# GpSimd rotates a state-space tile back only when VectorE begins the next tile's steps; products out of the states and the second attention two units later

**Trace summary.** One profiled execution on the slowest core, in us unless ns is written; L12 is line 12 of the kernel. 1 busy time (PEld: TensorE's weight loads), 2 busy tenths in 40 slices (PEclk: granted clock), 3 DMA queues, 4 the chain that ended last, 5 costly groups with the idle time before them and its releaser, 6 DMA issues.

```text
span 2967.5 us, 37386 instructions
## 1 busy us (share of the span) xinstructions
PE 2950.7 (99%) x13302; PEld 2428.2 (82%) x13302; DVE 2013.8 (68%) x2104; ACT 1731.3 (58%) x2454; POOL 494.0 (17%) x422
## 2 busy tenths in 40 slices
PE   9999999999999999999999999999999999999998
PEld 7888888888888888888877778888888888888887
DVE  6767654566667777676789996655566666666666
ACT  6776644547655455555665666544557555555555
POOL 1000110110035233320257660110000000000000
PEclk9999999999999999999999999999999999999999
DMA  8656666756666676666855555666665666666664
GB/s 257 182 160 197 198 201 193 201 184 197 194 194 220 191 224 205 208 221 185 268 186 188 186 177 179 215 208 210 205 203 185 200 195 193 192 192 194 192 191 162
DMA packets 298844, 588.43 MB, mean 198 GB/s; under 512 B 18464, under 2 KB 18480, under 8 KB 298352
## 3 DMA queue, kind: packets, MB, share of 16 engines
q1 hardware_dynamic: 292352, 563.61, 61.3%
q0 software_dynamic: 5952, 22.77, 2.5%
q10 hardware_dynamic: 432, 0.62, 0.1%
HBM read 574.35 MB, written 12.58 MB: 198 GB/s over the span
## 4 chain that ended last, share of the span: by engine, by line
PE 93%; DVE 3%; issue 1%; ACT 1%; DMA 1%; POOL 0%; SPq 0%; DVEq 0%; ACTq 0%; POOLq 0%
PE banks L1729 93%; DVE wlo L1115 1%; DMA raw<-in_w_in 1%; DVE W L1526 0%; ACT whi L610 0%; PE banks L1732 0%; DVE W L1518 0%; DVE banks L1519 0%; DVE banks L1521 0%; ACT L610 0%; ACT G L610 0%; ACT W L610 0%; DVE W L1386 0%; POOL G L516 0%; DVE banks L1520 0%
## 5 line engine op out<-in xcount | busy, mean ns | idle before, releaser
L1115 DVE TENSOR_TENSOR wlo<-raw,whi 128x1024 fp32r<-128x1024 f32 x1047 | 1391.9, 1334 | 863.9 <-ACT whi L610 857.0
L610 ACT ACTIVATE whi<-raw 128x1024 fp32r<-128x1024 f32 (+1 forms) x1049 | 1106.9, 1059 | 1047.5 <-PE banks L1729 937.8
L1729 PE MATMUL banks<-whi,Y 128*128 128x512 f32 x4800 | 1484.4, 389 | 0.3 <-DVE W L1214 0.2
L1729 PEld LDWEIGHTS banks<-whi,Y 128*128 128x128 f32 x4800 | 901.0, 188 | 188.1 <-issue 0.9
L1729 PE MATMUL banks<-wlo,Y 128*128 128x512 f32 x2400 | 933.7, 389 | 0.0
L1729 PE MATMUL banks<-whi,XH 128*128 128x512 f32 x1792 | 706.3, 394 | 7.4 <-DVE wlo L1115 6.9
L1729 PE MATMUL banks<-whi,XL 128*128 128x512 f32 x1792 | 698.1, 390 | 0.0
L1729 PE MATMUL banks<-wlo,XH 128*128 128x512 f32 x1792 | 698.0, 389 | 0.0
L1729 PEld LDWEIGHTS banks<-wlo,Y 128*128 128x128 f32 x2400 | 450.6, 188 | 93.2
L1729 PEld LDWEIGHTS banks<-whi,XH 128*128 128x128 f32 x1792 | 336.5, 188 | 87.0 <-issue 10.6
L1729 PEld LDWEIGHTS banks<-whi,XL 128*128 128x128 f32 x1792 | 336.4, 188 | 71.1
(11 more groups left out here) (256 smaller groups left out, 1187.9 us busy)
## 6 DMA issues: line engine op xcount, KB each, us to landing
raw<-in_w_in SPq DMA_DIRECT2D x383, 512.0 KB, 4.0
raw<-in_w_mlp_up SPq DMA_DIRECT2D x128, 512.0 KB, 3.9
raw<-in_w_mlp_down SPq DMA_DIRECT2D x128, 512.0 KB, 3.8
raw<-in_w_mlp_in SPq DMA_DIRECT2D x128, 512.0 KB, 3.8
raw<-in_w_mlp_out SPq DMA_DIRECT2D x128, 512.0 KB, 3.7
raw<-in_w_branch SPq DMA_DIRECT2D x80, 512.0 KB, 4.6
raw<-in_w_out SPq DMA_DIRECT2D x64, 512.0 KB, 4.3
tables<-G POOLq DMA_DIRECT2D x8, 1024.0 KB, 8.3
```

What stands on the lines that cost most here:

```text
L610: return nc.scalar.activation(out_, in_, f, **kw)
L1115: tt(wlo[:, i % RING, :], raw[:, i % RING, :], whi[:, i % RING, :].bitcast(F32), ALU.subtract)\
L1729: return nc.tensor.matmul(out_, l, r, start=start, stop=stop, **kw)
```

**Old kernel.**

| | before |
|---|---|
| median of 3 runs | 2968.84 us (2968.76 to 2969.53) |
| profiled execution | 2969.18 us, its span 2967.5 us |
| TensorE busy | 2950.7 us (99%) |
| VectorE busy | 2013.8 us (68%) |
| ScalarE busy | 1731.3 us (58%) |
| GpSimd busy | 494.0 us (17%) |
| granted TensorE clock | 0.999 |
| 1500 to 1780 us: first to last of GpSimd's 32 tiles | 1513.7 to 1777.7 us |
| 1580 to 1620 us: TensorE, VectorE, GpSimd busy | 39.07, 39.48, 31.43 us of 40 |
| 1700 to 1740 us: the same | 38.46, 37.08, 27.64 us of 40 |
| 1780 to 1820 us: the same | 40.00, 30.45, 2.88 us of 40 |

**Reference program.**

```python
def s5_mixer(xin, lam_re, lam_im, log_dt, b_re, b_im, c_re, c_im, d, w_glu, b_glu):
    # 64 groups of 16 channels, each drives a 64-dim complex diagonal state
    ...
    bu_re = jnp.einsum('blgh,gph->blgp', u, bb_re)
    bu_im = jnp.einsum('blgh,gph->blgp', u, bb_im)
    ...
    _, _, s_re, s_im = lax.associative_scan(combine, (a_re, a_im, bu_re, bu_im), axis=1)
    y = (jnp.einsum('blgp,ghp->blgh', s_re, c_re) - jnp.einsum('blgp,ghp->blgh', s_im, c_im))
    y = y.reshape(bsz, seq, S5_WIDTH) + d * xin
    g = jax.nn.gelu(y)
    return g * jax.nn.sigmoid(g @ w_glu + b_glu)

def second_block(x, ...):
    h = rmsnorm(x, norm1_g)
    proj = h @ w_in            # this product runs while S5 and the attention are worked off
    ...
```

**Patch.** GpSimd's tile j waits, besides the end of VectorE's scan of tile j, until VectorE has finished the `wlo` that stands just ahead of its steps for tile j + 1. The products out of the states stand at position S5Q + 10i + 15 in place of 13, the additions that read them, the gelu and its split one position later, and the attention's first head at 72 in place of 70.

```diff
-        S5Q, S5D, HQ2, HD2, GQ = 26, 5, 70, 5, 110
+        S5Q, S5D, HQ2, HD2, GQ = 26, 5, 72, 5, 110
+        def s5_place(j):
+            return S5Q + S5D * (j // 2) + 3 + j % 2
...
                     pool.wait_ge(S("s5_r_ready"), j + 1)
+                    if j + 1 < S5_TILES:
+                        pool.wait_ge(lo_done, u0[2, "a"] + s5_place(j + 1) + 1)
                     if j >= NS:
...
-                yield S5Q + 87
+                yield S5Q + 88
                 act.wait_ge(S("s5_y"), 8)
...
-                    yield S5Q + 88 + h
+                    yield S5Q + 89 + h
...
-                        yield S5Q + S5D * (j // 2) + 1
+                        yield S5Q + S5D * (j // 2) + 2
                         skip(j // 4 - 1)
-                    yield S5Q + S5D * (j // 2) + 3 + j % 2
+                    yield s5_place(j)
...
-                yield S5Q + 86
+                yield S5Q + 87
                 skip(7)
...
-                    yield S5Q + 89 + h
+                    yield S5Q + 90 + h
                     dve.wait_ge(S("s5_g_hi"), h + 1)
...
-                    yield S5Q + 2 * S5D * i + 13
+                    yield S5Q + 2 * S5D * i + 15
                     pe.wait_ge(S("s5_state_ready"), 4 * i + 4)
```

**Estimate beforehand.** TensorE was taken to bound the kernel, idle only for VectorE's wlo in this stretch. Of 7 us of stalls 3 to 4 go: 2968.8 - 3.5 = 2965.3 us, range 2961.5 to 2970.5 us.

**Outcome.** Slower: a run takes 0.55% more time than it did.

| | before | after |
|---|---|---|
| median | 2969.13 us (6 runs, 2968.76 to 2969.53 but for one of 11731.36) | 2985.41 us (6 runs, 2982.28 to 2988.66) |
| profiled execution | 2969.18 us, span 2967.5 us | 2986.01 us, span 2984.3 us |
| TensorE idle in the span | 16.8 us | 29.6 us |

The change makes the kernel slower: the ratio of after to before is 1.0055, with a 95% interval of 1.0043 to 1.0067, which is 16.3 us. The forecast was 2965.3 us with 2961.5 to 2970.5 as its range.

The account below looks back on a forecast made before the run.

Parts of the forecast that it names:

- That contention slows both engines, and that the change removes it: From 1500 to 1780 us: tile falls from about 6.6 to 4.3 us, wlo to about 1.35 us, 32 us less VectorE work.
- That some 7 us is the most this stage can give back: From 1500 to 1780 us: TensorE's 5.6 us idle plus 0.1 to 0.2 us hidden per stall cap any gain.
- That the even tile starts one wlo later but ends sooner after its start: Sync queue chain: even tile starts 1.2 us later, ends about 0.9 us sooner after its start; no change.
- That the odd tile is the risk, some 3 us late: Sync queue chain: GpSimd's odd tile ends some 3 us later against the units.
- That the weight loads limit the kernel before in the first pairs: First eight pairs: loads limit, so little gain expected; in the attention half about half of the stalls go.
- That moving products and attention by two units costs nothing: Products and attention: moving them by two units only keeps their waits satisfied.
- The slower side named in the prediction: Late odd tiles hold weight loads back, TensorE loses 0.7 us in each of 14 pairs: 2976 us; slower by over 0.2%: 0.10.

**Why the prediction was wrong.**

The main cause of the measured 16.3 us is that GpSimd's new wait makes the weight loads late. The table load for a tile four later waits in the sync queue until GpSimd has finished with the buffer, and the weight loads stand behind it in program order. Starting GpSimd's work one or more wlo later (wlo is VectorE's subtraction for one unit of weights, whi ScalarE's rounding ahead of it) holds that queue longer: it waited 196 us for GpSimd from 1500 to 1800 us, against 156 us in the kernel before, and ScalarE's wait for weights grew from 45.1 to 79.9 us. The same changed kernel with each table load three units later in the queue took 2967.7 us in place of 2985.4 us, and the queue's wait for GpSimd fell to 1.4 us. Where GpSimd does not have the new wait the same move of the table loads is worth nothing: 2969.5 against 2969.2 us in the kernel before, 2977.6 against 2977.9 us with only the products and the attention moved by two units (the shift). The wait put into the kernel before by itself took 2985.1 us, so it suffices.

Point by point:

- **That contention slows both engines, and that the change removes it: right in kind.** The subtraction into wlo fell from 1740 to 1298 ns on average, GpSimd's product to 1290 ns, VectorE's busy time in the whole run by 33 us, as forecast. GpSimd saved less: a tile was to fall from 6.6 to 4.3 us, and the 41.7 us over 32 tiles are 1.3 us each. The Trainium skill, page "SBUF — State Buffer", section "SBUF: two separate sides", says that VectorE with two SBUF inputs and GpSimd lock a shared port pair, each for its whole instruction, so that the other waits. The trace of the kernel before agrees in kind: GpSimd's products beside VectorE's steps on PSUM took 1.29 us, those beside a wlo up to 2.30 us, and wlo itself took 1.74 us on average, against a median of 1.23 us right after this stretch, where GpSimd is still.
- **That some 7 us is the most this stage can give back: not contradicted.** The best of the kernels, the change with later table loads, took 2967.7 us, 1.5 us under the kernel before, with an interval that holds no change.
- **That the even tile starts one wlo later but ends sooner after its start, so that the chain over the sync queue sees "no change" and little happens in the first eight pairs: this is the step that failed.** Counted from the end of the pair's first wlo, GpSimd had finished the even tile after 8.5 us in the kernel before and after 9.3 to 10.5 us with the change. It started 1.9 us later, not 1.2 us, since the put-off odd tile of the pair before stood in front of it (5.3 us after that wlo in place of 3.4 us). And it did not end sooner after its start in seven of the first eight of these rounds: it took 5.0 us, as before, its last addition 1.72 us beside the next wlo in place of 0.74 us. The first weight load behind it then took 5.8 us to the start of whi in the round at 1614 us, and 3.9 and 3.8 us in the next two; in the kernel before it was 4.1 us at 1615 us. A round runs from one pair of tiles to the next. The first eight took 138.9 us in place of 128.3 us, all fifteen 268.1 us in place of 255.9 us. The prediction put this chain at nothing.
- **That the odd tile is the risk, some 3 us late: too small, and not needed for the loss.** The table load behind it was issued 5.3 us after the end of the next pair's first wlo (1637.17 us), where it was 0.6 us in the kernel before (1623.46 us). But with the odd tiles set free from the wait, and the products and the attention still moved, the kernel took 2985.0 us, 7.1 us more than with that move alone: a late even tile is enough on top of the move. What late odd tiles cost was not separated from the contention that they avoid.
- **That the weight loads limit the kernel before in the first pairs: wrong.** With the queue freed in the kernel before, ScalarE's wait for weights fell from 45.1 to 12.5 us and the time stayed at 2969.5 us. The loads ran in time; TensorE's stalls of 5.6 us came from VectorE's own work.
- **That moving products and attention by two units costs nothing: wrong.** By itself it took 2977.9 us (8.7 us), and 2977.6 us with the queue freed, so this cost does not go through the queue. VectorE, which never waited for the products out of the states, now waits 12.3 us for them, and TensorE 10.2 us for wlo. The same wait of VectorE was 23.8 us in the fastest kernel, the change with later table loads, so waiting there is no price by itself; a cost only where contention leaves VectorE no time to spare fits all the runs. From 1780 to 1850 us TensorE also stands idle 2.6 us where it did not before. The additions now stand one unit ahead of the next pair's steps, where VectorE should be running ahead; that this position is what costs was not isolated from the move of the attention.
- **The slower side named in the prediction, 2976 us by late odd tiles holding back the weight loads: right that the queue and the weight loads carry the cost, wrong that it takes late odd tiles, and too small;** slower had been given one chance in ten.

With the whole change the shift adds nothing that can be measured to the wait (2985.4 against 2985.1 us). VectorE stands idle 39.9 us for whi there, so that it has time for the products; this reason is argued and not shown. Once the queue is free, the wait on GpSimd gains 9.9 us (2977.6 to 2967.7 us), which pays back the 8.3 us that the shift costs. The change with later tables thus sets a gain against a cost of the same size. The wait without the shift, with later tables, was not run, so whether it alone would gain stays open.

**What to carry to other kernels.**

Before you defer work on an engine with idle time, list what waits for the end of that work, the DMA queues' own waits among it; a transfer that waits for a buffer holds everything that stands behind it in its queue, and the engines that starve are not those that you moved. Put such a transfer where its buffer is free by the time the queue gets there: here three places in the order of issue were worth 17.7 us with the change, and nothing in the kernel before, whose loads came in time. A large saving of busy time on an engine (33 us here) is no gain while another loop through the same buffers sets the round; work out the whole round with each part at its new place.

**What the runs showed of the hardware.**

TensorE's granted clock fell twice in this stretch of the changed kernel, each time right after a stall; in the kernel before it was 1.00 in every 10 us from 1500 to 1830 us. In stretches of 2 us: us, then TensorE's busy time and those of the other engines, granted clock, DMA share and GB/s.

```profile
1552.00:1554.00 2.00, 0.29 (x2) 0.00 (x0) 1.97 (x2) 0.06 (x1) 1.92 (x3) 1.00 1.02 339
1554.00:1556.00 2.00, 1.71 (x5) 1.37 (x6) 1.20 (x2) 1.83 (x3) 0.83 (x1) 0.69 0.58 183
1556.00:1558.00 2.00, 2.00 (x7) 1.51 (x6) 1.14 (x2) 1.96 (x3) 0.00 (x0) 0.50 0.96 305
1558.00:1560.00 2.00, 2.00 (x16) 1.22 (x18) 0.35 (x1) 1.89 (x4) 0.00 (x0) 0.96 1.05 325
```

From 1552 to 1554 us TensorE was busy 0.29 us; then the clock was at 0.50, the lower of its two levels (1.2 GHz), for about 3 us, and was full again after. Over 1550 to 1560 us it was 0.83 on average, a loss of 1.7 us; the second fall, after 2 us from 1766 to 1768 us with 0.22 us of work, shows as 0.84 over 1770 to 1780 us, a loss of 1.6 us. The two make 3.3 us of the 4.0 us by which TensorE's busy time grew. So a stall can cost more than its own length. Not every stall does: the longest of this stretch, 2.42 us before 1624.48 us, left the clock at 1.00, while the fall at 1554 us followed one of 2.00 us.
